# Output projection of the mixing layers in three fp32r products with split factors

## The diff under test

Items 13 and 14 of the output projection, and item 12 for tt = 1, are multiplied in three fp32r products; item 12 for tt = 0 stays in fp32. ScalarE rounds the weights and the y tiles, VectorE forms the remainders. The low parts of the weights stand over the weights in their own slots (4, 5, 6), the high parts in slots 2, 0 and 1, whose feed-forward chunks are loaded after the last matmul that reads them. The parts of y stand in free stretches of U_R, H_R and FB_R.

```diff
+        yH = [v.rearrange("p (k t) -> p k t", k=KT) for v in (U_R[:, 0, 0:D_MODEL], H_R[:, 1, :])]
+        yL = [v.rearrange("p (k t) -> p k t", k=KT)
+              for v in (U_R[:, 1, 0:D_MODEL], FB_R[:, XR_COLS + KT * SEQ:XR_COLS + KT * SEQ + D_MODEL])]
+
+
+        def out_weights(item):
+
+            slot, width = item % WSLOTS, (WIDE if item < 14 else D_MODEL - 2 * WIDE)
+            high = (2, 0, 1)[item - 12]
+            return [w[:, s, 0:KT * width] for w, s in ((W, slot), (W_R, high), (W_R, slot))]
...
                     width = WIDE if item < 14 else D_MODEL - 2 * WIDE
                     if tt == 0:
                         arrived(item)
-                    view = k_tiles(W[:, item % WSLOTS, :], width)
-                    accumulate(v_bank()[:, 0:width], [(y_tile(k)[:, tt * P:(tt + 1) * P], view[:, k, :])
-                                                      for k in range(KT)]).then_inc(*v_full.up())
-                    released[item] = v_full, nv[0]
+                    whole, wh, wl = (k_tiles(w, width) for w in out_weights(item))
+                    bank = v_bank()
+                    if tt == 0 and item == 12:
+                        last = accumulate(bank[:, 0:width], [(y_tile(k)[:, 0:P], whole[:, k, :]) for k in range(KT)])
+                    else:
+                        if item == (12 if tt else 13):
+                            pe.wait_ge(*y_low(L, tt + 1))
+                        if item == 12 or tt == 0:
+                            pe.wait_ge(*wo_low(L, (3, 1, 2)[item - 12]))
+                        for k in range(KT):
+                            last = three_passes(pe, bank[:, 0:width], yH[tt][:, k, :], yL[tt][:, k, :],
+                                                wh[:, k, :], wl[:, k, :], k == 0, k == KT - 1)
+                    last.then_inc(*v_full.up())
+                    released[item] = released[(10, 8, 9)[item - 12]] = v_full, nv[0]
...
+            def round_out(item):
+
+                whole, high, _ = out_weights(item)
+                copy(high, whole).then_inc(*wo_high.up())
+
+            def round_y(tt):
+
+                copy(yH[tt][:, 0:6, :], XC[:, 0:6, tt * P:(tt + 1) * P])
+                copy(yH[tt][:, 6:8, :], qiT[:, 0:2, tt * P:(tt + 1) * P]).then_inc(*y_high.up())
+
+            for item in (13, 14):
+                act.wait_ge(*out_full(L, item))
+                round_out(item)
+
...
             act.wait_ge(*hn_ss(L, 1))
             rstd(20, NT * MEM_H, HD, hn_rstd)
+            act.wait_ge(*a_free(L, na[0]))
+            for tt in range(NT):
+                round_y(tt)
+            act.wait_ge(*v_full(L, OUT_V))
+            round_out(12)
             bank = group()
             copy(KTm[:, :, :], pair_of(bank), col("mk_g")).then_inc(*a_free.up())
...
+            def rest_out(item):
+
+                whole, high, low = out_weights(item)
+                dve.wait_ge(*wo_high(L, (3, 1, 2)[item - 12]))
+                less(low, whole, high).then_inc(*wo_low.up())
+
+            def rest_y(tt):
+
+                dve.wait_ge(*y_high(L, tt + 1))
+                less(yL[tt][:, 0:6, :], XC[:, 0:6, tt * P:(tt + 1) * P], yH[tt][:, 0:6, :])
+                less(yL[tt][:, 6:8, :], qiT[:, 0:2, tt * P:(tt + 1) * P], yH[tt][:, 6:8, :]).then_inc(*y_low.up())
+
+            rest_out(13)
             dve.wait_ge(*y_rstd(L, 1))
             yh = ysk[:, :, :].rearrange("p t (g d) -> p t g d", g=2)
             v.tensor_tensor(yh, yh, along(rs[:, 28:32].rearrange("p (t g) -> p t g", t=NT), SEQ), ALU.mult) \
                 .then_inc(*y_ready.up())
+            rest_out(14)
             dve.wait_ge(*a_free(L, A_KV))
             head_squares(kt_[:, :, :], HD, 20, hn_ss, tmp_at=rl.rearrange("p a b s -> p (a b) s"))
             dve.wait_ge(*hn_rstd(L, 1))
             kh = kt_[:, :, :].rearrange("p t (h d) -> p t h d", d=HD)
             v.tensor_tensor(kh, kh, along(rs[:, 20:28].rearrange("p (t h) -> p t h", t=NT), HD), ALU.mult) \
                 .then_inc(*hn_ready.up())
+            for tt in range(NT):
+                rest_y(tt)
 
...
                     bank = group()
                     x = X[:, tt, c0:c0 + width]
                     v.tensor_tensor(x, x, bank[:, 0:width], ALU.add).then_inc(*v_free.up())
+                    if tt == 0 and item == 12:
+                        rest_out(12)
```

More of the change, by code:

```diff
@@ L96 @@
 RAISES = {
+    "y_high": 2, "y_low": 2, "wo_high": 3, "wo_low": 3,
     "x_low": 4,
@@ L115 @@
 MEM_V = 24
+OUT_V = 15
 class Signal:
@@ L346, in trunk_kernel @@
         hn_ready = signal("hn_ready")
+        y_high, y_low = signal("y_high"), signal("y_low")
+        wo_high, wo_low = signal("wo_high"), signal("wo_low")
         ffn_g_ready = signal("ffn_g_ready")
@@ L397, in slot_of, with out_full @@
             return 0 if t == 0 else 1 + (t - 1) % LOOP_SLOTS
+        def out_full(L, item):
+            s = item % WSLOTS
+            return slot_full[s], (slot_loads(L, s, item=item) + 1) * 16
         def chunk_full(L, g, t):
```

## The program it belongs to

```python
x = x + y_mix @ w_out[i]            # y_mix (256, 1024) = concat(conv, ssd, attention), w_out (1024, 1024)
h = rms_norm(x, memx_norm_g[i])     # then memory cross-attention
x = x + memory_cross_attention(h, rms_norm(mem, mem_norm_g[i]), ...)
h = rms_norm(x, ffn_norm_g[i])
x = x + ffn(h)                      # layer 0: dense SwiGLU; layer 1: top-2 of 8 experts
```

## The kernel as it stood

| what | us |
|---|---|
| median of 3 runs | 1455.8 (1455.13 to 1456.78) |
| the profiled execution, its time / its span | 1460.32 / 1458.5 |
| TensorE busy, share of the span | 1378.1, 94% |
| VectorE busy / ScalarE busy | 1025.5, 70% / 857.5, 59% |
| chain that ended last: TensorE's share | 88% |
| output projection in the chain, layer 0 (tt 0, tt 1) | 14.04, 13.78 |
| output projection in the chain, layer 1 (tt 0, tt 1) | 14.04, 13.78 |
| first rounding of a feed-forward chunk in the chain, start, layer 0 | 213.38 |

### Profiler output for the unedited kernel

How to read it: one execution, slowest core, us unless ns; L and a number is a source line. 1 busy time by engine, 2 the same in 40 slices (tenths; PEclk the granted TensorE clock), 3 DMA queues, 4 the chain that set the end, 5 groups by cost and what they waited for, 6 DMA issues and landing times.

```text
span 1458.5 us, 22922 instructions
## 1 busy us (share of the span) xinstructions
PE 1378.1 (94%) x8814; PEld 1176.2 (81%) x8814; DVE 1025.5 (70%) x1543; ACT 857.5 (59%) x1299; POOL 30.7 (2%) x68
## 2 busy tenths in 40 slices
PE   7999988999989999869999999999999999999996
PEld 5867658999978776658889889888888888888885
DVE  2986145445427862357888888888898888888886
ACT  3144255344331352436777777777877777777775
POOL 1000000000000000000000000000000000000000
PEclk9999998999989999979999999999999999999998
DMA  9433213544632532235998989989989899899893
GB/s 379 191 142 130 110 68 108 196 173 178 239 146 92 222 124 112 87 144 212 364 398 307 388 335 369 386 313 372 406 297 371 352 355 386 324 375 399 304 367 132
DMA packets 37422, 377.43 MB, mean 259 GB/s; under 512 B 4560, under 2 KB 4832, under 8 KB 7680
## 3 DMA queue, kind: packets, MB, share of 16 engines
q1 hardware_dynamic: 33696, 365.97, 64.5%
q0 software_dynamic: 2416, 8.54, 2.3%
q10 hardware_dynamic: 1264, 2.29, 0.5%
HBM read 371.53 MB, written 5.24 MB: 258 GB/s over the span
## 4 chain that ended last, share of the span: by engine, by line
PE 88%; ACT 6%; DVE 2%; issue 2%; DMA 1%; ACTq 0%; POOLq 0%; DVEq 0%; POOL 0%
PE PA L470 15%; PE PA L777 14%; PE PA L779 14%; PE PA L778 14%; PE PA L804 6%; PE PA L800 6%; PE PA L801 6%; PE PV L470 4%; ACT FB_R L1079 2%; PE PV L895 1%; ACT HT L1079 1%; PE PV L801 1%; PE PV L804 1%; PE PV L800 1%; DMA rows<-rows_dram 1%
## 5 line engine op out<-in xcount | busy, mean ns | idle before, releaser
L1486 DVE TENSOR_TENSOR W_R<-W,FB_R 128x2048 fp32r<-128x2048 f32 (+1 forms) x399 | 699.5, 1755 | 129.3 <-ACT FB_R L1079 128.7
L1079 ACT ACTIVATE FB_R<-W 128x2048 fp32r<-128x2048 f32 (+1 forms) x399 | 591.2, 1482 | 7.4 <-PE PV L804 7.3
L777 PE MATMUL PA<-FB_R,HT_R 128*96 128x256 f32 x1408 | 404.8, 288 | 2.9 <-DVE HT_R L1486 2.9
L779 PE MATMUL PA<-FB_R,HT_R 128*96 128x256 f32 x1408 | 394.8, 280 | 0.0
L778 PE MATMUL PA<-W_R,HT_R 128*96 128x256 f32 x1408 | 394.4, 280 | 0.0
L777 PEld LDWEIGHTS PA<-FB_R,HT_R 128*96 128x96 f32 x1408 | 228.3, 162 | 13.6 <-issue 3.0
L778 PEld LDWEIGHTS PA<-W_R,HT_R 128*96 128x96 f32 x1408 | 228.3, 162 | 10.6
L779 PEld LDWEIGHTS PA<-FB_R,HT_R 128*96 128x96 f32 x1408 | 227.7, 162 | 0.0
L800 PE MATMUL PA<-FB_R,U_R 128*96 128x512 f32 (+1 forms) x396 | 156.5, 395 | 8.1 <-ACT U_R L1079 8.1
L801 PE MATMUL PA<-W_R,U_R 128*96 128x512 f32 (+1 forms) x396 | 155.1, 392 | 0.0
L470 PE MATMUL PA<-W,HT 128*128 128x384 f32 (+3 forms) x576 | 146.9, 413 | 5.2 <-ACT HT L1079 5.2
(11 more groups left out here) (314 smaller groups left out, 1412.4 us busy)
## 6 DMA issues: line engine op xcount, KB each, us to landing
W<-wffn_dram SPq DMA_DIRECT2D x200, 1536.0 KB, 8.6
W<-wmix_dram SPq DMA_DIRECT2D x32, 1536.0 KB, 7.9
H<-mem_dram ACTq DMA_DIRECT2D x2, 1024.0 KB, 6.3
X<-x_dram SPq DMA_DIRECT2D x2, 512.0 KB, 4.5
normed_rows<-H POOLq DMA_DIRECT2D x1, 1024.0 KB, 10.6
out_dram<-X POOLq DMA_DIRECT2D x1, 1024.0 KB, 12.3
H<-normed_rows,next_tok POOLq DMA_INDIRECT x8, 11.4
out_dram<-Z,this_tok POOLq DMA_INDIRECT x8, 8.7
```

What stands on the lines that cost most here:

```text
L777: pe.matmul(dst, a_high, b_high, start=start, stop=False, skip_group_check=True)
L779: return pe.matmul(dst, a_low, b_high, start=False, stop=stop, skip_group_check=True)
L1079: return act.activation(dst, src, ACT.Copy, scale=scale)
L1486: return v.tensor_tensor(dst, whole, high, ALU.subtract)
```

## On the chip

New time over old: 0.9924, so faster.

The changed kernel took 1446.7 us (median of 4 runs, 1444.78 to 1447.22), the kernel before beside it 1456.29 us (4 runs, 1455.13 to 1458.81). The ratio is 0.9924, 95% interval 0.991 to 0.9938. It is not the quotient of the two medians, which is 0.9934: the medians differ by 9.6 us, the ratio stands for 11.1 us and its interval for 9.0 to 13.1 us.

A forecast was written before the change was run, and what follows sets the result against it. TensorE was taken to bound the kernel at the output projection: 4.3 us less a layer, 8.6 us in two layers, side work and late loads adding nothing. So 1455.8 - 8.6 = 1447.2 us, range 1445.0 to 1450.5.

The forecast's parts named there:

- 27.8 - 23.55 = 4.25 us a layer: Output projection, each layer: 12.3 + 11.25 = 23.55 us in place of 27.8, given as 4.3 us less.
- The price of a product: Projection's fp32r matmuls, priced by columns from the dense layer's 0.234 us for 512: 0.176 us for 384, 0.117 for 256.
- The fp32 block that stays: Item 12 in the projection's first half, kept in fp32: 384/1024 of 14.04 us, 5.27 us.
- Items 13 and 14 of the first half: Projection's first half, in three fp32r products: 24 x 0.293 = 7.03 us.
- the second half: Projection's second half, all in three fp32r products: 24 x (2 x 0.176 + 0.117) = 11.25 us.
- The side work: Rounding items 13 and 14 (4.8 us) fits ScalarE's idle 6.99 us; item 13's remainder (3.4 us) fits VectorE's 4.63 us.
- about 1 us to spare: Item 12's rounding and remainder (2.9 + 3.4 us) end about 170.6; TensorE reaches the second half at about 171.7.
- The late loads: First feed-forward chunks load some 45 us later, still about 25 us before their first rounding at some 209 us, costing nothing.
- The strongest way to the other side: Late ScalarE and VectorE cost some 5 us a layer, chunk loads delay the experts: about 1458 us; chance of slower 0.03.
- the low parts of y: Parts of y, 1.1 us rounding and 1.3 us remainder a half, done about 162 us, before fp32 item 12 ends at 164.3.

The follow-up runs named there:

- second measurement: The changed kernel again, nothing edited, in more rounds beside the kernel before: 1448.46 us beside 1456.67 us, ratio 0.9941 (0.9928 to 0.9955).

## Review

### Why the prediction was right

The forecast was 1447.2 us, 8.6 us less than before; measured were 9.6 us less (ratio 0.9924, interval 0.991 to 0.9938) and, in a second measurement, 8.2 us less (0.9941, 0.9928 to 0.9955). The first ratio, 11.1 us, leaves the forecast just outside its interval; the second has it inside. The two stretches of the projection account for 8.44 us. That the first median, 1446.7 us, lay within 0.5 us of the forecast is in part luck: the second was 1448.46 us, and 27.8 - 23.55 = 4.25 us a layer had been rounded up to 4.3 before it was doubled, which is 8.5 us and not 8.6.

**Main cause.** TensorE multiplies the output projection faster in three fp32r products than in fp32. The projection, with the four transposes between its halves, ran without a pause on the path before and runs without one now: 28.25 us became 24.04 us in layer 0, 28.26 became 24.03 us in layer 1, 8.44 us together. With every product put back in fp32 and all other parts of the change kept, the ratio to the kernel before was 1.0002 (0.9987 to 1.0016). With one of the three column blocks (384 of 1024 columns) put back in both halves it was 0.9971 (0.9958 to 0.9983), where the stretches of that kernel, 26.02 us, give 0.9969.

**The price of a product.** The forecast scaled the start-to-start distance of the dense layer's 512-column matmuls, 0.234 us, by columns. It came out: 0.174 us for 384 columns and 0.118 us for 256, against 0.176 and 0.117. The fp32 block that stays was put at 5.27 us, a share of the whole half by columns, and took 5.43 us; the fp32 stretch has 0.27 us at its start that the next block (5.16 us) has not. Items 13 and 14 of the first half took 7.00 us (7.03 forecast), the second half 11.17 us (11.25).

**Why a fifth and not a quarter.** An fp32 block of 384 columns took 5.16 us, 1.68 ns for each column and k tile; that is four times 0.420 ns, where one column at 2.4 GHz is 0.417 ns. The Trainium skill, "FP8 and Floating Point Precision", section TensorE Precision Notes, has true fp32 as four passes (high by high, high by low, low by high and low by low); by that rule, the trace agrees: 0.420 ns is within 1% of one column. Three products leave out low by low, yet an fp32r matmul took 0.174 us for 384 columns, 0.452 ns a column. Three times 0.452 over four times 0.420 is 0.81, so the saving on the converted blocks is 19% where counting passes gives 25%. What makes an fp32r column dearer than a quarter of an fp32 one was not tested. Pricing from rows of fp32r matmuls kept the forecast from that error.

**The side work hid.** The forecast put the rounding of the weights into idle time of ScalarE and VectorE ahead of the projection. It fell there: an idle 6.99 us of ScalarE became 2.54 us and 4.63 us of VectorE became 1.35 us, with the next step of each on time. The block of 384 columns that stays in fp32 for the first token tile is rounded only after that product has read it, and the forecast gave its rounding and remainder about 1 us to spare. With this rounding done twice, 2.82 us more, the projection grew by 1.96 us a layer, which leaves 0.86 us to spare.

**The late loads cost nothing that shows.** The first feed-forward load went out at 176.84 us instead of 134.74, landed at 183.2 us and was wanted at 200.71 us: 17.5 us to spare, where the forecast had about 25. The forecast took some 209 us for the first rounding, which is an entry of the old chain at 213.38 us less the 4.3 us gained; that entry is the second chunk, and the timeline before has the first at 208.33 us, 5 us earlier. The misreading changed nothing in the sum, as the loads were off the path either way. With the loads delayed in the same way in the old kernel, and nothing else changed, the ratio was 0.9996 (0.9981 to 1.0012). In the changed kernel the stretch behind layer 1's projection, where its late loads fall, stayed at 862.1 us (862.19 before).

**The strongest way to the other side**, the fp32r products held up by late side work by some 5 us a layer, did not happen: the low parts of y ended some 1.5 us or more before the fp32 block did. With the rounding of that block's weights doubled, their low part was the last thing TensorE waited for, for 1.72 us, so the mechanism is real; it lay 0.86 us away.

**What the forecast had no term for** is scatter of the rest of the kernel. Over the seven traces of the kernel before, the changed one and their variants, the stretch ahead of the first projection was 154.07 to 159.01 us and that between the projections 378.60 to 380.79 us, in kernels with the change and without. The two first profiles differ by 14.1 us, of which 5.6 us are this. The second stretch goes with TensorE's granted clock: from 410 to 430 us it was 0.74 in the two traces with over 380.5 us between the projections and 0.83 or 0.91 in the other five. Neither the products nor the late loads nor the side work decide it: with the products in fp32 and the loads late it was 378.62 us without the side work and 380.59 us with it, but 378.60 us in the changed kernel, which has the side work too.

### What to carry to other kernels

Price a change of number format from the start-to-start distance of matmuls of the new format in the same trace, by columns; counting passes would have promised a quarter where a fifth was there. When a product stays first in its old form so that its factor can be split behind it, add up rounding plus remainder against the products in between: here 6.2 us against 7.4 us, and doubling the rounding showed how little of it was slack. Look for the first reader of a load in its engine's timeline and not in the chain, which here named only the second. Before two profiles are subtracted, cut both at the changed stretch and see whether the untouched pieces agree.

### What the runs showed of the hardware

An fp32r matmul of 384 columns started every 0.174 us, 0.452 ns a column, while an fp32 product took four times 0.420 ns a column; a column at 2.4 GHz is 0.417 ns. The Trainium skill, "TensorE: Matmul & The Clock Gate", section "Wait — 56ns, not 53.3ns?", has columns over 2.4 GHz plus about 2.5 ns for back-to-back matmuls, which would be an estimated 162.5 ns here. The fp32r rows, 11 ns longer, differ from that, and the measurement decides. The fp32 records are nearer to it: two stand for each product, 5.16 us / 16 = 322.5 ns apart, and if each holds two passes, 768 columns at 2.4 GHz are 320 ns.

The start of the kernel runs at a different pace from run to run. Busy time by stretch, from 18 to 22 us, of the kernel before and then of the one with item 13 in fp32, which have the same instructions there (stretch, its length, busy time with counts of TensorE, its weight loads, VectorE, ScalarE and GpSimd, then granted clock, DMA share, GB/s):

```profile
18.00:22.00 4.00, 4.00 (x15) 3.35 (x14) 0.00 (x0) 0.00 (x0) 0.00 (x0) 1.00 1.01 428
```

```profile
18.00:22.00 4.00, 4.00 (x20) 3.52 (x19) 0.00 (x0) 1.12 (x2) 0.00 (x0) 1.00 1.02 430
```

TensorE is busy throughout in both, but got through 15 matmuls in one and 20 in the other, with the granted clock recorded as 1.00. The same 192 entries of the chain took 46.85 and 43.84 us. In two other traces the record shows what such a slow start is. This is the old kernel with the late refill alone, which has the same instructions there too:

```profile
14.00:16.00 2.00, 2.00 (x7) 1.56 (x6) 0.35 (x2) 1.97 (x4) 0.00 (x0) 0.51 1.02 425
18.00:20.00 2.00, 2.00 (x11) 1.77 (x10) 0.00 (x0) 0.00 (x0) 0.00 (x0) 1.00 1.00 419
```

At a granted clock of 0.51, the lower of the two levels (1.2 and 2.4 GHz), TensorE got through 7 matmuls in 2 us, and at 1.00 through 11; before that it had stood idle for 2.59 us. The kernel before shows 5 and 6 matmuls in the same two stretches, with 1.00 recorded in both. So it probably was on the lower level too and the recorded clock missed it, but no record shows that. The Trainium skill, "TensorE: Matmul & The Clock Gate", section "What's actually happening", says that the default state is throttled and activity releases it; by that rule, the trace above agrees, with 0.51 first and 1.00 later.

A second place is recorded in every trace. TensorE pauses for 8 us ahead of the attention logits (108.9 to 116.9 us before, 107.1 to 115.1 us changed). The granted clock from 110 to 130 us was 0.91 in two of the seven traces, the kernel before and the one all in fp32, and 1.00 in the others. The logits then took 2.82 and 3.09 us, where 1.75 us is usual. The pause was the same each time; whether the clock fell was not tied to any edit.
